# A second norm's scaling on ScalarE, its weights multiplied in at the copies behind the transposes

## The edit

The scaling of a tile moves from VectorE to ScalarE and multiplies by the row's factor alone. Behind the transposes the columns lie on partitions, so the weights are one value per partition for each of the eight pieces; the copy of a bank becomes eight copies of 128 columns, each scaled by a column of the constants `vecs`. The two-column halo copy and the sample rows' copy are split in the same way. The broadcast weights and their 512 KB load are gone. On ScalarE the scaling of tiles 0 to 2 of a block stands among the sums of squares and the copies of the pool, that of tile 3 in the block that follows; the last block's four stand behind the first tap of unit 2 of the up-projection. The sample rows' scaling stays on VectorE with one operand less.

```diff
@@ scalar @@
+        def normed2(b, t):
+            e.wait_ge(s_rs2, 4 * b + t + 1)
+            e.wait_ge(s_sq2, 4 * b + t + 1)
+            c = 17 + 4 * b + t
+            e.activation(out=xn2[t][:], in_=x2[t][:], func=AF.Copy, scale=rstd[:, c:c + 1]).then_inc(s_xn2)
...
         def evac_tr2(b, t):
             e.wait_ge(s_tr2, t2(b, t) + 1)
...
             if t == 3 and b in (1, 2):
-                e.activation(out=h2[b + 1][:, :, 0:2], in_=src[:, :, 126:128], func=AF.Copy)
-            e.activation(out=h2[b][:, :, c0:c0 + 128], in_=src, func=AF.Copy).then_inc(s_te2)
+                for k in range(8):
+                    e.activation(out=h2[b + 1][:, k, 0:2], in_=src[:, k, 126:128], func=AF.Copy, scale=V(V_G2 + k))
+            for k in range(8):
+                ins = e.activation(out=h2[b][:, k, c0:c0 + 128], in_=src[:, k, :], func=AF.Copy, scale=V(V_G2 + k))
+            ins.then_inc(s_te2)
...
             if b < last:
                 evac_in(b + 1, range(4))
+            if b >= 2:
+                normed2(b - 2, 3)
             tanh_gate(b - 1)
...
             square2(b - 1, 1)
             gelu_y(b)
             square2(b - 1, 2)
+            normed2(b - 1, 0)
             evac_pool(b)
+            normed2(b - 1, 1)
             square2(b - 1, 3)
+            normed2(b - 1, 2)
...
+        normed2(last - 1, 3)
         tap2(0)
         for t in range(4):
             evac_tr2(last - 1, t)
         e.wait_ge(s_tr2, SAMP2 + 1)
-        e.activation(out=h2[3][:, :, BT + 2:BT + 2 + NS], in_=rb(("tr2", "s")).bitcast(BF16).rearrange("p (k n) -> p k n", k=8)[:, :, 0:NS], func=AF.Copy).then_inc(s_te2)
+        for k in range(8):
+            ins = e.activation(out=h2[3][:, k, BT + 2:BT + 2 + NS], in_=rb(("tr2", "s")).bitcast(BF16)[:, 128 * k:128 * k + NS], func=AF.Copy, scale=V(V_G2 + k))
+        ins.then_inc(s_te2)
         tanh_gate(last)
...
         for t in range(4):
             square2(last, t)
         tap2(2)
+        for t in range(4):
+            normed2(last, t)
         for t in range(4):
             evac_tr2(last, t)
         gate(2)
@@ vector @@
-        def normed2(b, t):
-            e.wait_ge(s_rs2, 4 * b + t + 1)
-            e.wait_ge(s_sq2, 4 * b + t + 1)
-            e.wait_ge(s_g2b, 16)
-            c = 17 + 4 * b + t
-            STT(out=xn2[t][:], in0=x2[t][:], scalar=rstd[:, c:c + 1], in1=g2B[:], op0=ALU.mult, op1=ALU.mult).then_inc(o.up(s_xn2))
...
             xadd(b - 1, 0)
             xadd(b - 1, 1)
-            normed2(b - 1, 0)
             xadd(b - 1, 2)
...
-            normed2(b - 1, 1)
             xadd(b - 1, 3)
             if b < last:
                 pool_less(b + 1)
-            normed2(b - 1, 2)
...
-            normed2(b - 1, 3)
...
-                STT(out=xn1[0][0:NS, :], in0=xs2[0:NS, :], scalar=rstd[0:NS, 33:34], in1=g2B[0:NS, :], op0=ALU.mult, op1=ALU.mult).then_inc(o.up(s_xns))
+                TS(out=xn1[0][0:NS, :], in0=xs2[0:NS, :], scalar1=rstd[0:NS, 33:34], scalar2=None, op0=ALU.mult).then_inc(o.up(s_xns))
...
         for t in range(4):
             xadd(last, t)
-        for t in range(4):
-            normed2(last, t)
@@ sync @@
-        e.dma_start(out=g2B[:], in_=g2b_d).then_inc(s_g2b, 16)
```

More of the change, by code:

```diff
@@ L32 @@
 TL = NS + 4
-V_G1, V_PS, V_DS, V_CW, V_CB, V_IC, V_IO, V_HP, V_IE, V_D8 = 0, 8, 12, 16, 148, 192, 256, 320, 321, 338
-NV = 370
+V_G1, V_PS, V_DS, V_CW, V_CB, V_IC, V_IO, V_HP, V_IE, V_D8, V_G2 = 0, 8, 12, 16, 148, 192, 256, 320, 321, 338, 370
+NV = 378
 SP_ARE, SP_AIM, SP_LDT, SP_BRE, SP_BIM, SP_CRE, SP_CIM = 0, 16, 32, 48, 304, 560, 816
@@ L66, in build_program @@
     dk_d = din("dk", [32, 512])
-    g2b_d = din("g2b", [128, D])
     g3b_d = din("g3b", [128, D])
@@ L191, in build_program @@
     xn2 = [sb("xn2_%d" % i, [128, D], BF16, o_ + 2048 * i) for i in range(4)]; o_ += 8192
-    g2B = sb("g2B", [128, D], F32, o_)
     sin9 = sb("sin9", [128, NE, NQ], F32, o_)
@@ L223, in build_program @@
     sem = lambda name: st.enter_context(nc.semaphore("s_" + name))
-    s_vecs, s_s5p, s_idb, s_wglu, s_poolw, s_wout, s_g2b, s_g3b = (sem(n) for n in ("vecs", "s5p", "idb", "wglu", "poolw", "wout", "g2b", "g3b"))
+    s_vecs, s_s5p, s_idb, s_wglu, s_poolw, s_wout, s_g3b = (sem(n) for n in ("vecs", "s5p", "idb", "wglu", "poolw", "wout", "g3b"))
     s_stg = [sem("stg%d" % i) for i in range(8)]
@@ L1550, in _pack_inputs @@
     skip = A(inp["s5_d"])[0].reshape(4, 8, 16)
+    vecs[:, V_G2:V_G2 + 8] = A(inp["norm_ffn_g"])[0].reshape(8, 128).T
     vecs[:, V_D8:V_D8 + 32] = np.tile(skip.transpose(2, 1, 0).reshape(16, 32), (8, 1))
@@ L1571, in _pack_inputs @@
         "w_out": A(inp["w_out"])[0], "w_up": np.ascontiguousarray(w_up), "w_down": A(inp["ffn_w_down"])[0],
-        "vecs": vecs, "g2b": row(inp["norm_ffn_g"]), "g3b": row(inp["norm_final_g"]),
+        "vecs": vecs, "g3b": row(inp["norm_final_g"]),
         "dk": dk.reshape(32, 512), "ident": np.eye(128, dtype=f32), "s5p": s5p,
```

## The program it belongs to

```python
def _rmsnorm(x, g):
    xf = x.astype(jnp.float32)
    y = xf * lax.rsqrt(jnp.mean(xf * xf, axis=-1, keepdims=True) + EPS)
    return (y * g.astype(jnp.float32)).astype(x.dtype)

    x = x + jnp.concatenate([y_s5, y_pool], axis=-1) @ w_out
    h = _rmsnorm(x, norm_ffn_g)
    y_ffn, new_conv = _conv_ffn(h, conv_buf, ffn_w_up, ffn_conv_w, ffn_conv_b, ffn_w_down)
    x = x + y_ffn
```

## Baseline

| | |
|---|---|
| time, median of 3 runs | 791.72 us (791.5 to 792.76) |
| profiled execution, its own time | 787.71 us |
| span of its slowest core | 786.6 us (cores: 781.0 to 786.6 us) |
| TensorE busy | 670.8 us (85%) |
| VectorE busy | 503.1 us (64%) |
| ScalarE busy | 322.3 us (41%) |
| GpSimd busy | 219.2 us (28%) |
| chain of waits, TensorE's share | 71% |
| chain of waits, VectorE's and ScalarE's shares | 8% and 4% |

### One profiled run, no edit

One profiled execution on the slowest core, in us unless ns is written; L12 is line 12 of the kernel. 1 busy time (PEld: TensorE's weight loads), 2 busy tenths in 40 slices (PEclk: granted clock), 3 DMA queues, 4 the chain that ended last, 5 costly groups with the idle time before them and its releaser, 6 DMA issues.

```text
span 786.6 us, 11975 instructions; the slowest of 8 cores (781.0 to 786.6 us)
## 1 busy us (share of the span) xinstructions
PE 670.8 (85%) x4397; PEld 326.5 (42%) x4464; DVE 503.1 (64%) x461; ACT 322.3 (41%) x420; POOL 219.2 (28%) x218
## 2 busy tenths in 40 slices
PE   0466167977867889899999999999999999999995
PEld 0234044534434344444444444444444444444442
DVE  5998935958969656577777777776767742222222
ACT  4874266723343453444544454445444221111111
POOL 6780420011020213154354443433333210000000
PEclk9986676989887999999999999999999999999999
DMA  8638753327054442065335252121210443333220
GB/s 254 221 47 145 238 182 111 129 96 237 33 159 141 149 151 108 1 107 104 59 65 97 54 89 47 30 52 27 49 32 1 146 156 107 107 107 111 92 96 30
DMA packets 35226, 81.97 MB, mean 104 GB/s; under 512 B 4960, under 2 KB 15056, under 8 KB 35136
## 3 DMA queue, kind: packets, MB, share of 16 engines
q1 hardware_dynamic: 26592, 61.11, 23.3%
q0 software_dynamic: 8576, 20.09, 15.1%
HBM read 79.12 MB, written 22.96 MB: 130 GB/s over the span
## 4 chain that ended last, share of the span: by engine, by line
PE 71%; DVE 8%; issue 5%; ACT 4%; DMA 4%; POOL 4%; SPq 1%; DVEq 0%; ACTq 0%; POOLq 0%
PE ps L773 38%; PE ps L812 20%; PE ps L630 6%; PE ps L559 2%; POOL sb_rstd L1419 1%; DMA kd<-sb_KB 1%; DMA sb_T8s<-kd 1%; PE ps L618 1%; DVE sb_hM L1247 1%; DVE sb_x L1215 1%; POOL sb_stae L1417 1%; PE ps L541 1%; DMA sb_s5p<-s5p 1%; POOL sb_tred L1442 1%; DMA sb_yg<-ym 1%
## 5 line engine op out<-in xcount | busy, mean ns | idle before, releaser
L773 PE MATMUL ps<-sb_h,sb_w_up 128*128 128x512 bf16 x1372 | 312.9, 379 | 5.8 <-DVE sb_cvt L1239 3.6
L1038 ACT ACTIVATE sb_cvt<-ps,sb_vecs 128x1024 f32<-128x1024 f32 (+1 forms) x88 | 105.9, 1203 | 167.3 <-PE ps L775 90.6
L1237 DVE SCALAR_TENSOR_TENSOR sb_cvt<-ps,sb_vecs,sb_cvt 128x1023 f32<-128x1023 f32 (+1 forms) x88 | 112.8, 1282 | 84.3 <-ACT sb_cvt L1038 84.3
L773 PEld LDWEIGHTS ps<-sb_h,sb_w_up 128*128 128x128 bf16 x1408 | 112.7, 97 | 129.4 <-issue 5.1
L1509 POOL TENSOR_TENSOR sb_actT<-sb_cvt 128x1024 bf16<-128x1024 f32 (+1 forms) x44 | 103.6, 2354 | 205.5 <-DVE sb_cvt L1239 186.2
L812 PE MATMUL ps<-sb_w_dn,sb_actT 128*128 128x512 bf16 x689 | 151.2, 379 | 0.9 <-issue 0.2
L1239 DVE SCALAR_TENSOR_TENSOR sb_cvt<-ps,sb_vecs,sb_cvt 128x1022 f32<-128x1022 f32 x88 | 112.8, 1282 | 9.2
L812 PEld LDWEIGHTS ps<-sb_w_dn,sb_actT 128*128 128x128 bf16 x704 | 68.8, 98 | 83.1 <-issue 0.4
L1417 POOL TENSOR_SCALAR sb_stae<-sb_stat 128x1 f32<-128x1 f32 (+1 forms) x51 | 21.4, 420 | 287.4 <-ACT sb_yo L1073 142.7
L1073 ACT ACTIVATE sb_yo<-sb_xd 128x1024 f32<-128x1024 f32 (+1 forms) x17 | 18.0, 1057 | 129.9 <-DVE sb_xd L1403 129.9
L559 PE MATMUL ps<-sb_hT,sb_w_in 128*128 128x512 bf16 x186 | 47.6, 418 | 22.8 <-ACT sb_uJ L858 15.8
(11 more groups left out here) (215 smaller groups left out, 618.5 us busy)
## 6 DMA issues: line engine op xcount, KB each, us to landing
sb_x<-x SPq DMA_DIRECT2D x24, 512.0 KB, 7.3
sb_w_up<-w_up POOLq DMA_DIRECT2D x22, 512.0 KB, 5.1
x<-sb_x SPq DMA_DIRECT2D x16, 512.0 KB, 3.0
sb_xd<-x SPq DMA_DIRECT2D x16, 512.0 KB, 4.0
y<-sb_yo SPq DMA_DIRECT2D x16, 512.0 KB, 2.9
sb_w_dn<-w_down POOLq DMA_DIRECT2D x22, 256.0 KB, 6.5
sb_x1b<-x SPq DMA_DIRECT2D x8, 512.0 KB, 7.5
sb_stg<-w_in SPq DMA_DIRECT2D x8, 512.0 KB, 13.4
```

The source lines that it names most:

```text
L773: ins = e.matmul(o[:, i * 512:(i + 1) * 512], lhsT=w, rhs=h2[2 * u + i][:, k, 0:512], start=(k == 0), stop=(k == 7))
L1038: e.activation(out=cvt[:, n % 2, gv, 0:1024 - c0], in_=bank(2 * pair(h), 2)[:, c0:1024], func=AF.Identity, scale=cw(ch, 2), bias=cb(ch)).t ...
L1237: STT(out=c1, in0=p1, scalar=cw(ch, 1), in1=c1, op0=ALU.mult, op1=ALU.add).then_inc(o.up(s_v))
```

## Measured

Change in run time: +2.2%.

The changed kernel takes 809.56 us (median; 808.05 to 811.33 us), 1.0223 of the time before (95% interval 1.0187 to 1.0259): slower by about 18 us, where 800.2 us was forecast (range 795.5 to 803.5 us). The profiled execution took 808.05 us.

What follows compares the result with a forecast made beforehand. TensorE was taken to set the end, with 71% of the chain of waits. Terms -1 +3 +7 were summed to +9 us, less half a microsecond for the dropped load: 800.2 us, range 795.5 to 803.5.

Steps and rivals of the forecast that it cites:

- the joins that were named: Gate projection and last block, where TensorE waits for copies behind the transposes: 3 us and some 7 us later.
- the blocks: Block ends: VectorE without seventeen passes starts the next scan work about 3 us earlier; after give-backs, 1 us of gain kept.
- the dropped load: The 512 KB load of the weights, no longer made: half a microsecond off the time.
- VectorE's relief: Between blocks, two passes no longer stand ahead of the next block's scan work, which begins about 3 us earlier.
- the sample rows' step: Third block: ScalarE's extra passes delay TensorE's work on the sample rows, taking back some gain; no separate size given.
- The price of a piece: Copies of 128 columns back to back on ScalarE: pitch 0.17 to 0.27 us, 3.3 us more for four tiles.
- The join at the gate projection: Gate projection at 284.19 us takes banks freed by the tiles' and the sample's split copies: 3 us later.
- The last join: Last block: about 4 us of scalings on ScalarE plus 3.3 us of copies; TensorE resumes some 7 us later.
- The two waits for copies: Output projection held by the copies behind the transposes, taking back part of about 3 us gained; no separate size given.

## Review

### Why the prediction was wrong

The main cause: the weights came to the copies behind the transposes as one scale operand per partition, which made each tile's one copy into eight, and each of the eight dearer by 0.09 us. Four tiles took 8.33 us on ScalarE for 3.75 us, TensorE's waits that ended on such copies grew from 3.2 us to 20.4 us, and the kernel took 1.0223 of its time. With the split copies alone the ratio was 1.0213; with the scalings alone moved to ScalarE, 1.0038; with everything but the operand of the pieces, 1.0101. By these ratios the operand is worth about 10 us of the 18, the pieces as such about 5 us (1.0101 against 1.0038), and the moved scalings 3 us; by their 95% intervals the first two hold to about 4 us and the last to about 2 us.

The direction was right, and so were the joins that were named, places where TensorE waits for the copies: banks that the copies free too late, and the first unit over the second half of the rows, which needs every copied tile. The sum was a gain of 1 us in the blocks, losses of 3 and 7 us at two joins, and half a microsecond off for the dropped load: 8.5 us. All three main terms came out worse in the trace, a loss of 3.9 us in the blocks and losses of 6.1 and 8.9 us at the joins. The step that failed most is the first: the prediction set the dear copies against VectorE's relief in the blocks and kept a gain.

- The blocks: 1 us of gain forecast, 3.9 us of loss measured. This is the largest miss. VectorE's relief came as forecast, though sixteen passes left VectorE and not seventeen (461 instructions became 445): the third block's scan work began at 182.26 us for 184.72 us, which is 3.1 us earlier when counted from TensorE's first wait for a residual addition. It was spent in four steps. The output projection then waited 3.39 us for copied tiles, where it had waited 1.10 us. Behind that wait TensorE's clock fell, and the same work took 1.7 us more (11.99 us for 10.30 us). Scalings ahead of the sample rows' activation held TensorE for 4.75 us, where it had been held 2.68 us. And in the next block the copies held the output projection again, for 2.09 us where the kernel before shows no wait there. The four add up to about 8 us, and about 1 us of it was made up at other waits. Without split copies the relief would have held: with the scalings alone moved, TensorE waited 4.76 us at the sample rows' step as well, and the blocks still gained 2.5 us; with pieces that lacked the operand they gained 2.3 us. So the copies cost the blocks 6.5 us, of which 6.2 us went away with the operand.
- The price of a piece. The prediction took 0.17 to 0.27 us from copies that had no such operand, and reckoned with about 0.22 us. The pieces took 0.26 us with the operand, at the upper end of these bounds, and 0.17 us without. So four tiles cost 4.6 us more and not 3.3, about 1.3 us of the miss at each join. Every row that it extrapolated from was without the operand. The trace of the kernel before had the difference in sight, though at another type: a tap of 1024 columns with two such operands took 1.20 us and a plain copy of as many 1.02 us, 0.09 us an operand if nothing else differs. The Trainium skill has it (ScalarE: Activation LUTs, What ACT_TABLE_LOAD costs): each pointer operand of one value per partition adds about 93 ns to an instruction. The runs come near it, with 76 to 90 ns.
- The join at the gate projection: 3 us forecast, 6.1 us measured. TensorE's waits grew by 4.9 us. Beside the four tiles' 32 pieces, the halo's eight pieces of two columns, which the prediction didn't count, held ScalarE for 1.15 us where one instruction had held it for 0.06 us (283.92 to 283.98 us), and the sample rows' eight took 1.75 us for 0.32 us. A piece of two columns costs 0.14 us, more than half of one of 128. The other 1.2 us are the gate projection itself: its sixteen matmuls took 6.59 us for 5.36 us, at a granted clock of 0.50 and then 0.57 where it had been 0.68.
- The last join, at the first unit over the second half of the rows: 7 us forecast, 8.9 us measured. The four scalings came out as said (4.25 us for about 4); the copies took 4.6 us more for 3.3. With those scalings given back to VectorE this join was 4.5 us shorter, and the ratio was 1.0185. Behind the join TensorE ran at half its clock for 5 us where it had done so for 3.4 us, which is most of the 0.9 us that the rest of the span grew by.
- The dropped load: no row stood behind its half microsecond, and no run dropped the load alone. Up to TensorE's first wait for a residual addition the trace shows no gain: that wait ended at 161.89 us for 161.25 us.

The two waits for copies and the sample rows' step were foreseen, but lumped together and taken for less than the relief; the clock was not foreseen. TensorE's timeline at the sample rows' step, before and changed:

```profile
230.28 0.57 PE L746 MATMUL ps<-sb_ygS,sb_w_glu 128*128 128x16 bf16 x16 [2.68 <-ACT sb_ygS L1019]
```

```profile
233.12 0.57 PE L743 MATMUL ps<-sb_ygS,sb_w_glu 128*128 128x16 bf16 x16 [4.75 <-ACT sb_ygS L1031]
```

Granted clock of TensorE in stretches of the changed kernel (columns: stretch, length, busy time and matmuls, granted clock, share and rate of DMA), the beginnings of the two output projections, and the last join and what follows it:

```profile
209.70:213.00 3.30, 3.30 (x11) 0.66 0.02 5
255.30:258.50 3.20, 3.20 (x8) 0.50 0.00 0
342.00:347.00 5.00, 4.87 (x17) 0.50 0.00 0
348.00:353.00 5.00, 4.93 (x33) 1.00 0.00 0
```

The same of the kernel before, for both output projections and for what follows the last join:

```profile
210.70:214.00 3.30, 3.30 (x16) 1.00 0.02 5
251.10:257.90 6.80, 6.80 (x31) 1.00 0.00 0
322.60:326.00 3.40, 3.40 (x12) 0.51 0.00 0
```

The granted clock is a share of 2.4 GHz; its two levels are 1.00 and 0.50, which is 1.2 GHz, and a value between them is the mean of a stretch with both. Before, both projections ran at 1.00. In the changed kernel the one that had waited 3.39 us began at 1.00, fell to 0.50 at about 210.8 us and so shows 0.66 over its first 3.3 us; the second, which had waited 2.09 us behind transposes that already ran at 0.50, began at 0.50. With pieces without the operand the first wait was 1.77 us, and that projection ran at 1.00. By these rows dear copies were paid for twice, once in the wait and once in the clock behind it. That the clock fell for the wait is suggested and not shown: no run changed a wait alone, and with the split copies alone the second of the two projections began at 1.00 behind a wait of 1.73 us.

What was not settled: the traced steps of the changed kernel add up to 18.9 us and its ratio to 17.7 us, and for the other runs the two differ by up to 2.2 us. By the traced steps the operand has a larger share (13.1 us) and the moved scalings a smaller one (1.3 us) than by the ratios, so the order of the causes is firmer than their sizes.

### What to carry to other kernels

Moving a per-column factor behind a transpose turns it into a per-partition operand, and one wide instruction into one for each group of 128 columns; price that by the pitch of instructions of the same form, operand included, and count every small companion copy (halo, tail rows) as a full instruction. Busy shares gave no warning, since ScalarE was idle for more than half of the span: look for the engine that waits on the instruction being split, and for what stands in order behind it. A wait added in front of TensorE can cost more than its length if the matmuls behind it run at the lower clock (here 1.7 us more, behind a wait of 3.39 us).

### What the hardware showed that was not expected

An operand of one value per partition costs ScalarE 0.08 to 0.09 us an instruction at 2, 16 and 128 columns alike. A copy of two columns with it came every 0.14 us in a row of eight (0.06 us without), one of 128 columns every 0.26 us (0.17 us). VectorE scaled four tiles of 1024 columns by the row's factor alone at 0.76 us for one, where the form with factor and weights took 1.28 us.

```profile
323.99 0.76 DVE L1373 TENSOR_SCALAR sb_xn<-sb_x,sb_rstd 128x1024 bf16<-128x1024 f32 x1 [0.95 <-POOL sb_rstd L1426]
```
